# A hybrid decoder trunk: two RMSNorms folded into the products behind them, rows transposed by halves, last down products ordered by columns

## The diff under test

The norms ahead of the feed-forward (`ffn0`) and of the recurrence (`mix1`) no longer scale the rows before the transposes. TensorE transposes the rows of `X` as they are: the first 512 columns while the product before still works on its last piece, the other 512 inside the first product of the next stage. ScalarE squares the columns by halves, and the root of a row is applied where it is a scale of ScalarE or VectorE: in the silu and in the product with the up values, in the values and gates of the recurrence, and in the copy of the heads' outputs. The forget gates lie transposed, so a row of the roots is made by a product with a diagonal matrix and multiplied in by VectorE ahead of the sigmoid. The last two down products of the feed-forward are ordered by columns of the output; the last one's weights lie in another place, and so the places of all chunks behind it change. The lower bound's exponential is computed earlier. The norm ahead of the experts (`ffn1`) was already of this form.

```diff
-FOLDED = ("ffn1",)
+FOLDED = ("ffn0", "mix1", "ffn1")
...
-            enqueue(("ff", g, 2), sd, down_parts(w_down_ffn[0], g))
+            enqueue(("ff", g, 2), sd if g < FG - 1 else sb_, down_parts(w_down_ffn[0], g))
...
-    enqueue_pair("c", C_ORDER[0], w_c)
+    assert sa == SPLIT - 2
+    enqueue(("c", C_ORDER[0], 0), sa, plain_parts(w_c, 0, 512 * C_ORDER[0]))
     enqueue_ff(2, FG - 1)
+    turn[0] += 1
+
+    def later_slot():
+        turn[0] += 1
+        return (SPLIT - turn[0]) % SPLIT
+
+    enqueue(("c", C_ORDER[0], 1), later_slot(), plain_parts(w_c, 1, 512 * C_ORDER[0]))
     for c in C_ORDER[1:]:
-        enqueue_pair("c", c, w_c)
+        for half in range(2):
+            enqueue(("c", c, half), later_slot(), plain_parts(w_c, half, 512 * c))
     for half in range(2):
         for c in range(2):
-            enqueue(("oc", c, half), turn[0] % SPLIT, plain_parts(w_oc, half, 512 * c))
-            turn[0] += 1
+            enqueue(("oc", c, half), later_slot(), plain_parts(w_oc, half, 512 * c))
...
+        ROOT_ROW = XN[:, 1, 512:768]
+        ROOT_DIAG = XN[:, 1, 768:1024].rearrange("p (t q) -> p t q", t=T)
+        SQUARES = {"ffn0": [A[0][:, 512 * n:512 * n + 512] for n in range(4)],
+                   "mix1": [A[4][:, 512 * n:512 * n + 512] for n in range(4)],
+                   "ffn1": [hbuf[:, n % 2, :] for n in range(4)]}
+
+        def root_of(name):
+
+            at = FRS + 2 * FOLDED.index(name)
+            return [small[:, at + t:at + t + 1] for t in range(T)], small[:, at:at + 2]
...
+                            if c:
+                                pe.wait_ge(sem("acc_free"), 2)
+                                transposed_part(X, "ffn0", range(KD // 4))
...
-            transposed(XN, "ffn0", (sem("xn_ready"), 4))
-            pe.wait_ge(sem("acc_free"), 4)
-            for g in range(FG + 1):
-                if g < FG:
-                    banks = [claim(("gu", g, t)) for t in range(T)]
-                    for last in token_product(("ff", g, 0), 0, [b[0][:, :] for b in banks], 0, 0):
-                        pass
-                    half_used(last, ("ff", g, 0))
-                if g > 0:
-
+            def second_rows(name, sums, turns=work):
+
+                pe.wait_ge(sem("acc_free"), sums)
+                transposed_part(X, name, range(KD // 4, KD // 2), turns)
+                rest.extend((name, j) for j in range(KD // 4, KD // 2))
+
+            def hidden_rows(g):
+
+                for t in range(T):
+                    evacuated(pe, ("gu", g, t))
+                ps, b = claim(("ht", g))
+                for f in range(2):
                     for t in range(T):
-                        evacuated(pe, ("gu", g - 1, t))
-                    ps, b = claim(("ht", g - 1))
+                        last = nc.tensor.transpose(ps[:, 256 * f + P * t:256 * f + P * t + P],
+                                                   hbuf[:, g % 2, 256 * t + P * f:256 * t + P * f + P], ident)
+                last.then_inc(bank_full(b), 1)
+
+            def down_steps(i, sums):
+
+                w = [v.rearrange("p (f n) -> p f n", f=2) for v in split(("ff", i, 2))]
+                evacuated(pe, ("ht", i))
+                for t, c in sums:
                     for f in range(2):
-                        for t in range(T):
-                            last = nc.tensor.transpose(ps[:, 256 * f + P * t:256 * f + P * t + P],
-                                                       hbuf[:, (g - 1) % 2, 256 * t + P * f:256 * t + P * f + P], ident)
-                    last.then_inc(bank_full(b), 1)
-                if g < FG:
-                    for t, last in enumerate(token_product(("ff", g, 1), 1, [b[0][:, :] for b in banks], 0, 0)):
-                        last.then_inc(bank_full(banks[t][1]), 1)
-                    done_at[("ff", g, 1)] = filled(banks[1][1])
-                if g > 0:
-                    i = g - 1
-                    w = [v.rearrange("p (f n) -> p f n", f=2) for v in split(("ff", i, 2))]
-                    evacuated(pe, ("ht", i))
-                    steps = [(f, t, c) for f in range(2) for t in range(T) for c in range(2)]
-                    if i == FG - 1:
-
-                        steps = [(f, t, c) for t in range(T) for c in range(2) for f in range(2)]
-                    for f, t, c in steps:
                         h_ = [hT[:, i % 2, m, 256 * f + P * t:256 * f + P * t + P] for m in range(2)]
                         last = three(acc[2 * t + c][:, :], h_, [v[:, f, 512 * c:512 * c + 512] for v in w],
                                      i == f == 0, i == FG - 1 and f == 1)
-                        if i == FG - 1 and f == 1 and (t, c) != (T - 1, 1):
-                            last.then_inc(sem("ffn_sums"), 1)
-                    last.then_inc(sem("down_used"), 1)
-                    done_at[("ff", i, 2)] = (sem("down_used"), i + 1)
-
-
-            transposed(XN, "mix1", (sem("xn_ready"), 6))
-            project_T("c", 2, "f0")
-            project_T("c", 0, "q0")
+                    if (t, c) == (T - 1, 1):
+                        last.then_inc(sem("down_used"), 1)
+                        done_at[("ff", i, 2)] = (sem("down_used"), i + 1)
+                    elif i == FG - 1:
+                        last.then_inc(sem("ffn_sums"), 1)
+
+            for j in range(KD // 4):
+                evacuated(pe, ("ffn0", j))
+            for g in range(FG):
+                banks = [claim(("gu", g, t)) for t in range(T)]
+                for t, last in enumerate(token_product(("ff", g, 0), 0, [b[0][:, :] for b in banks], 0, 0)):
+                    if g == t == 0:
+                        second_rows("ffn0", 4, side)
+                half_used(last, ("ff", g, 0))
+                if g > 0:
+                    hidden_rows(g - 1)
+                for t, last in enumerate(token_product(("ff", g, 1), 1, [b[0][:, :] for b in banks], 0, 0)):
+                    last.then_inc(bank_full(banks[t][1]), 1)
+                done_at[("ff", g, 1)] = filled(banks[1][1])
+                if 0 < g < FG - 1:
+                    down_steps(g - 1, [(t, c) for t in range(T) for c in range(2)])
+            last_two = FG - 2, FG - 1
+            down_steps(last_two[0], [(0, 0), (1, 0)])
+            hidden_rows(FG - 1)
+            down_steps(last_two[0], [(0, 1)])
+            down_steps(last_two[1], [(0, 0), (1, 0)])
+            down_steps(last_two[0], [(1, 1)])
+            down_steps(last_two[1], [(0, 1)])
+            pe.wait_ge(sem("acc_free"), 6)
+            transposed_part(X, "mix1", range(KD // 4))
+            down_steps(last_two[1], [(1, 1)])
+
+            for j in range(KD // 4):
+                evacuated(pe, ("mix1", j))
+            for n, _ in enumerate(project_T_steps("c", 2, "f0")):
+                if n == 1:
+                    second_rows("mix1", 8, side)
+            for n, _ in enumerate(project_T_steps("c", 0, "q0")):
+                if n == 1:
+                    pe.wait_ge(sem("root_diag"), 1)
+                    ps, b = claim("root_row", side)
+                    for t in range(T):
+                        last = nc.tensor.matmul(ps[:, P * t:P * t + P], consts[:, C_ONE:C_ONE + P], ROOT_DIAG[:, t, :],
+                                                start=True, stop=True)
+                    last.then_inc(bank_full(b), 1)
...
+            next(pieces)
             for n in range(CROSS + 1):
                 level(0, n)
-                for _ in range(2):
+                for _ in range(2 if n < CROSS - 1 else CROSS - n):
...
+            def square_part(name, c, waits):
+
+                if c and name == "ffn1":
+                    act.wait_ge(sem("part_squares"), 4 * FOLDED.index(name) + 2)
+                for t in range(T):
+                    act.wait_ge(*waits[t])
+                    nc.scalar.activation(SQUARES[name][2 * c + t], X[:, t, 512 * c:512 * c + 512], ACT.Square,
+                                         accum_out=small[:, PART + 2 * c + t:PART + 2 * c + t + 1])\
+                        .then_inc(sem("part_squares"), 1)
+
+            def part_root(name):
+
+                m = FOLDED.index(name)
+                act.wait_ge(sem("part_ms"), m + 1)
+                nc.scalar.activation(small[:, MS:MS + 2], small[:, MS:MS + 2], ACT.Sqrt).then_inc(sem("part_rms"), 1)
+
+            def rows_read(name, sums):
+
+                evacuate_T(name, gain[name], range(KD // 4))
+                square_part(name, 0, [(sem("acc_free"), sums + 1), (sem("acc_free"), sums + 2)])
+                evacuate_T(name, gain[name], range(KD // 4, KD // 2))
+                square_part(name, 1, [(sem("acc_free"), sums + 3), (sem("acc_free"), sums + 4)])
...
-            norm(1, (sem("acc_free"), 3), (sem("acc_free"), 4))
-            evacuate_T("ffn0", gain["ffn0"])
+            rows_read("ffn0", 0)
+            part_root("ffn0")
+            act.wait_ge(sem("part_rs"), 1)
...
```

(163 more changed lines are left out.)

## What the kernel has to compute

```python
h = rmsnorm(x, norm_mix[0]);  x = x + mixer_ab(h)            # w_in_ab, attention heads, w_out_ab
h = rmsnorm(x, norm_ffn[0]);  x = x + swiglu(h)              # 256 rows, D = 1024, D_FF = 2816
h = rmsnorm(x, norm_mix[1])
q, f_logit, i_in, g = split(h @ w_in_c, 4)                   # recurrence, 8 heads of 128
f = lb + (1 - lb) * sigmoid(f_logit); k = 1 - f
o = hgrn2(q * 128 ** -0.5, k, i_in, log f)                   # S_t = diag(f) S + k i^T, o = S^T q
x = x + (rmsnorm_per_head(o) * silu(g)) @ w_out_c
h = rmsnorm(x, norm_ffn[1]);  x = x + moe_top2_of_8(h)       # D_FF_EXPERT = 3584
return rmsnorm(x, norm_final)

def rmsnorm(x, gain): return x * rsqrt(mean(x * x) + 1e-6) * gain
def swiglu(h):        return (silu(h @ w_gate) * (h @ w_up)) @ w_down
```

## Where the time went without the edit

| | |
|---|---|
| median of 3 executions | 1576.27 us (1576.23 to 1580.05) |
| profiled execution | 1579.78 us, span 1577.9 us |
| busy share of the span | PE 95%, PEld 79%, DVE 74%, ACT 62% |
| granted clock, mean of the span | 0.977 |
| granted clock, 182 to 194 us | 0.86 |
| granted clock, 360 to 372, 372 to 384, 384 to 396, 396 to 408 us | 0.98, 0.78, 0.53, 1.00 |
| DVE busy, 420 to 460 us (the recurrence's levels) | 26.57 us of 40 |

### Profiler output for the unedited kernel

One profiled execution on the slowest core, in us unless ns is written; L12 is line 12 of the kernel. 1 busy time (PEld: TensorE's weight loads), 2 busy tenths in 40 slices (PEclk: granted clock), 3 DMA queues, 4 the chain that ended last, 5 costly groups with the idle time before them and its releaser, 6 DMA issues. The chain is left out here.

```text
span 1577.9 us, 18584 instructions
## 1 busy us (share of the span) xinstructions
PE 1492.3 (95%) x7647; PEld 1248.1 (79%) x7647; DVE 1174.0 (74%) x1065; ACT 980.4 (62%) x843; POOL 8.0 (1%) x12
## 2 busy tenths in 40 slices
PE   4988899996999889999999999999999999999995
PEld 4875788885988678888888888888888888888884
DVE  4565454544566687889889889889889888988983
ACT  4455444434345467777677677677777677777762
POOL 1000000000000000000000000000000000000000
PEclk9999999997999989999999999999999999999998
DMA  9342265554344379999999999999999999999971
GB/s 309 107 134 86 80 213 187 187 187 134 114 143 143 110 267 333 354 359 352 356 357 361 346 363 369 340 357 375 338 358 372 353 343 366 362 336 372 363 285 42
DMA packets 149150, 430.46 MB, mean 273 GB/s; under 512 B 9865, under 2 KB 32698, under 8 KB 149050
## 3 DMA queue, kind: packets, MB, share of 16 engines
q1 hardware_dynamic: 146128, 426.80, 75.0%
q10 hardware_dynamic: 2930, 2.39, 0.5%
HBM read 428.11 MB, written 1.05 MB: 272 GB/s over the span
## 5 line engine op out<-in xcount | busy, mean ns | idle before, releaser
L1791 DVE TENSOR_TENSOR hi_lo_e<-raw,hi_lo_e 128x2048 fp32r<-128x2048 f32 x168 | 384.4, 2289 | 103.7 <-ACT hi_lo_e L1303 101.8
L1791 DVE TENSOR_TENSOR hi_lo<-raw,hi_lo 128x2048 fp32r<-128x2048 f32 x168 | 380.7, 2285 | 25.5 <-ACT hi_lo L1303 25.0
L1303 ACT ACTIVATE hi_lo_e<-raw 128x2048 fp32r<-128x2048 f32 x168 | 321.7, 1918 | 108.3 <-PE work L503 60.3
L1303 ACT ACTIVATE hi_lo<-raw 128x2048 fp32r<-128x2048 f32 x168 | 322.2, 1919 | 88.8 <-PE work L503 56.5
L501 PE MATMUL work<-hi_lo,xt 128*128 128x512 f32 x776 | 307.7, 397 | 1.3 <-ACT A L1107 1.0
L503 PE MATMUL work<-hi_lo,xt 128*128 128x512 f32 x776 | 302.8, 390 | 0.0
L502 PE MATMUL work<-hi_lo,xt 128*128 128x512 f32 x776 | 302.6, 390 | 0.0
L336 DVE TENSOR_TENSOR hi_lo<-raw,hi_lo 128x2048 fp32r<-128x2048 f32 x69 | 157.8, 2290 | 141.1 <-ACT hi_lo L330 141.1
L330 ACT ACTIVATE hi_lo<-raw 128x2048 fp32r<-128x2048 f32 x69 | 131.6, 1911 | 123.6 <-PE work L503 65.7
L501 PEld LDWEIGHTS work<-hi_lo,xt 128*128 128x128 f32 x776 | 145.8, 188 | 31.0 <-ACT A L1107 1.4
L503 PEld LDWEIGHTS work<-hi_lo,xt 128*128 128x128 f32 x776 | 145.6, 188 | 30.6
(11 more groups left out here) (265 smaller groups left out, 1850.1 us busy)
## 6 DMA issues: line engine op xcount, KB each, us to landing
raw<-in_w_gate_moe SPq DMA_DIRECT2D x112, 1024.0 KB, 7.1
raw<-in_w_up_moe SPq DMA_DIRECT2D x112, 1024.0 KB, 6.9
raw<-in_w_down_moe SPq DMA_DIRECT2D x112, 1024.0 KB, 7.2
raw<-in_w_in_c SPq DMA_DIRECT2D x32, 512.0 KB, 4.4
raw<-in_w_in_ab SPq DMA_DIRECT2D x24, 512.0 KB, 9.2
raw<-in_w_gate_ffn SPq DMA_DIRECT2D x22, 512.0 KB, 3.7
raw<-in_w_up_ffn SPq DMA_DIRECT2D x22, 512.0 KB, 4.7
raw<-in_w_down_ffn SPq DMA_DIRECT2D x22, 512.0 KB, 4.2
```

The source lines that it names most:

```text
L1303: nc.scalar.activation(ring_slot(c)[0], raw[:, raw_slot(c), :], ACT.Copy).then_inc(sem("split_hi"), 1)
L1791: nc.vector.tensor_tensor(low_, raw[:, raw_slot(c), :], high_.bitcast(F32), ALU.subtract).then_inc(sem("split_lo"), 1)
```

## Measured

New time over old: 0.9898, so faster.

The changed kernel took 1561.33 us (1561.17 to 1562.71), the kernel before 1578.16 us beside it; the ratio is 0.9898, with a 95% interval of 0.9881 to 0.9914: 1.0% faster. The profiled execution took 1561.17 us (span 1559.3 us, mean granted clock 0.986). Between the two spans lie 18.6 us, more than the 16.8 us between the medians: the profiled execution of before, 1579.78 us, was one of its longer ones.

What follows compares the result with a forecast made beforehand. TensorE, 95% busy, was taken to set the end, so what a handover loses the kernel loses. Terms: 5.2 + 9.4 - 2 = 12.6 us, so 1563.7 us, range 1557 to 1571.

Steps and rivals of the forecast that it cites:

- First handover: Into the feed-forward, last projection matmul to first gates matmul: of 8.9 us, 2 us transposes and 1.7 us stall stay; gain 5.2 us.
- Second handover: From the feed-forward's end into the recurrence: 18.7 us lost before, 6 us counted as staying; gain given as 9.4 us.
- a new wait: Before the recurrence's first transposes: residual on VectorE stands behind a chunk's split, 1.9 us of ScalarE and 2.3 us of VectorE.
- Recurrence: Forget gates pass root row, multiplication, sigmoid and bounds in sequence, so VectorE's next low part comes late: minus 2 us.
- The way to the other side: In the recurrence, root scaling makes VectorE set the levels' pace; 13 us given back, for 1577 us; no chance stated.

## Looking back

### Why the prediction was right, and where its terms were off

The kernel went from 1578.2 to 1561.3 us. Most of the gain has two causes, some 6 us each by the traces: the rows ahead of the feed-forward are transposed before they are normed, and the last down weights are split into another of the three places of `hi_lo`, so that their split no longer waits for the product before. With the first alone the kernel took 1569.8 us; with both, and the recurrence's norm left whole, 1562.7 us. That second kernel kept two small parts of the change as well, an exponential moved ahead (0.3 us by the trace) and a new order of the pieces of products between the recurrence's levels (1.8 us); no run had the place alone. The fold of the recurrence's norm, the larger part of the edit, brings the rest at most: 1561.3 us against 1562.7 and 1563.3 us without it, differences that the intervals do not separate, and by the traces no more than 0.7 us from the second last down product to the recurrence's output projection.

**What bounds the stages.** The prediction held that TensorE sets the end, so that what a handover loses the kernel loses. It holds: with the feed-forward's norm alone folded, the stages behind started 6.1 us earlier, and their length up to the recurrence's output projection was 165.4 us against 166.1 us. No later wait took the gain back.

**First handover: forecast 5.2 us, measured 6.1 us.** It was forecast that 2 us of transposes stay and that the root, with its table load, holds up the next split for 1.7 us. The mechanism is there in the trace (root, high part, low part, then TensorE), but TensorE waited 0.42 us for it. The size of that stall was the term that was off.

**Second handover: forecast 9.4 us, measured 11.1 us.** The first product of the recurrence came 10.3 us earlier behind the second last down product (after 29.65 us before, 19.37 us now), and at the end of the recurrence's second product the lead was 11.1 us: its start runs at full clock (0.56 before, from 390 to 396 us, and 1.00 now), less eight transposes and the root row's product that now lie inside. The forecast of a new wait was right in kind and place: the residual stands behind the split of the chunk that takes the second last product's place, and TensorE waits 4.23 us. The forecast counted 6 us for it with the clock behind; the wait and 3.4 us at half speed make 5.9 us (an estimate). With that split moved behind the first rows the wait vanished, the first product started 5.0 us earlier, and the kernel took 1557.6 us. The term that was too small is what the kernel before lost here, put at 18.7 us. The sum counted a low clock only in the recurrence's first product, but behind the wait of 4.6 us the last down product, too, began at the lower clock (busy time of each engine, granted clock, DMA share, GB/s):

```profile
371.62:375.00 3.38, 3.38 (x8) 2.70 (x9) 0.44 (x1) 0.00 (x0) 0.00 (x0) 0.52 0.85 291
```

That is some 1.6 us more, an estimate from these 3.38 us at 0.52, and about the 1.7 us by which the forecast fell short. What the forecast left open is which part of the edit wins this handover. It is the moved place first: beside the folded feed-forward, with whole rows normed again and the down products one after the other, the kernel still took 1562.7 us, and from the second last down product to the first product of the recurrence it was 6.3 us faster than without the move, 3.1 us of it waiting for the hidden values and 2.9 us a last down product that no longer ran at a lower clock. The fold of the norm then brings the first product forward by another 5.2 us.

**Recurrence: forecast 2 us lost, measured 2.2 us net, but of another make.** From the end of its second product to the wait of its output projection it took 111.1 us before and 113.3 us now. It was forecast that root row, multiplication, sigmoid and bounds in sequence make the next low part on VectorE 2 us late. Behind the first half of the gates, ahead of the levels, no wait of TensorE comes from that. Behind the second half a low part does come late, by 4.1 us against the kernel without the row of roots, and the next level is made only after it: TensorE waits 2.43 us in the middle of the levels, and a lower clock follows. In all the row of roots costs 4.4 us of TensorE's time, by the run without it (152.71 us against 157.16 us from the second last down product to the output projection), 4.0 us of them in this stretch. So the fold's 5.2 us are nearly all given back by its own root row. Against it stands the new order of pieces, which the forecast did not count: with it and whole rows normed the stretch took 109.3 us, 1.8 us less than before, and the waits ahead of the first two levels, 0.73 and 0.99 us before, shrank to one of 0.36 us. So the step had the late low part right and its cost at half of what it is. That the net size came out is luck: an uncounted gain of 1.8 us stood against the missing 2 us.

**The sum.** Forecast 12.6 us and 1563.7 us, measured 16.8 us between the medians and 1561.3 us. The forecast started from a median of 1576.3 us over three executions. Those of the kernel before lie at 1576.2, 1576.3, 1580.1 and 1580.4 us, so the fourth moved the median to 1578.2 us; from the forecast's own start the gain is 14.9 us. Up to the recurrence's output projection the traces account for 15.9 us (6.9 us ahead of the second last down product, of which 6.1 us belong to the first handover, and 9.0 us from there). The other 2.7 us of the spans lie in code that did not change, where the first 8 us behind the wait of the recurrence's output projection ran partly at the lower clock in one execution (0.74 and 0.81 granted) and at full clock in the other, and the router's product at the lower in the one (3.47 us) and at the higher in the other (1.99 us). The router's product flips in the same way between two kernels that both have the change (1.99 and 3.54 us), so the 2.7 us are not put down to the change.

**The way to the other side** was that VectorE would set the pace of the recurrence's levels and give 13 us back. VectorE did hold TensorE up there once, for 2.43 us, and the row of roots gave 4.4 us back, not 13.

### What to carry to other kernels

When a norm is folded to start transposes early, look first at what else stood in the same gap: here the move of one buffer's place gave some 6 us, as much as the fold that worked (6.1 us). Where an in-order engine both splits weights and serves a handover, a split whose buffer is not yet free should not stand ahead of the residual; moving one such split was worth 3.6 us by the trace and 3.8 us between the medians. A root taken out of the rows comes back where the product lies transposed, and if its scaling makes two engines wait for each other, it can cost as much as the fold wins.

### What the runs showed of the hardware

- A wait of TensorE can cost more than itself. In the changed kernel, after 4.23 us of waiting, the next stretch was granted half of full speed, 1.2 GHz (busy time of each engine, granted clock, DMA share, GB/s):

```profile
366.00:370.00 4.00, 0.49 (x4) 0.49 (x5) 3.46 (x3) 0.00 (x0) 0.00 (x0) 1.00 0.15 44
370.00:373.40 3.40, 3.40 (x12) 2.83 (x11) 2.30 (x5) 2.90 (x8) 0.00 (x0) 0.50 0.72 257
```

  The level rose again while TensorE kept working (1.00 from 373.4 to 380 us). With whole rows normed and the down products one after the other, 3.1 us behind a wait of 1.50 us were granted 1.00. The Trainium skill, page "TensorE: Matmul & The Clock Gate", section "What's actually happening", says that the gate knows two levels only; the trace agrees, with matmuls of 256 columns 0.21 us apart in the one (the kernel before, at 391 us) and 0.12 us in the other (the changed kernel, at 374 us), and means such as 0.63 where a stretch holds both.
- The row scale on ScalarE isn't free: the silu of 128x256 took 384 ns with a constant scale and 474 ns with one from memory. The Trainium skill, page "ScalarE: Activation LUTs", section "What ACT_TABLE_LOAD costs", gives about 93 ns for each such operand, and the trace agrees with 90 ns. On VectorE the product with the up values went from 418 to 479 ns. Both fell into slack: the groups of the feed-forward stayed 16.8 us apart.
